# Eight sample rows projected in plain float32 from the raw weights, spread over four column tiles

## The chip, the cores and the metric

The kernel runs on one core of one Trainium2 chip. The metric is the device time of one execution in microseconds (us), the median over runs. TensorE (PE) multiplies matrices into PSUM, and PEld is its loading of the stationary operand. VectorE (DVE), ScalarE (ACT) and GpSimd (POOL) work on elements, and SyncE (SP) issues most DMAs. Each engine takes its instructions strictly in the order in which the program wrote them, and waits on semaphores.

## The reference, cut to what matters

The reference is one step of a one-layer decoder with parallel branches, for 1024 prompt rows and, with the same weights, 8 sample rows. Only its first product is touched here:

```python
h = rms_norm(x, norm1_g)                       # 1024 prompt rows + 8 sample rows, 1024 wide
z = h @ w_in + b_in                            # 1024 x 5376, all float32
u, va, q, k, vb, gate_a, gate_b = split(z)     # 512, 512, 3*256, 3*256, 3*256, 1024, 1024
q, k = rope(q), rope(k)                        # then dilated attention, three groups of 4 heads
```

After it come a spatial gate, attention in three groups (dilation 1, 4 and 16), two gated projections, w_o, a mixture of 32 experts and a last norm. The outputs are both sets of rows, the key and value rows, and the normalised v rows of the sample.

## The kernel before, in words

The kernel keeps the normed, transposed rows h^T in SBUF as a pair: `hh` (float32r, the rounded part) and `hl` (the rest), 1032 columns, of which the last 8 are the sample rows. w_in is taken in chunks of 256 columns (1 MB). The first stage has thirteen: v, q, k and va of group 0; v, q, k and va of group 1; v, q and k of group 2; then two chunks of u. Below they are called v0, q0, k0, va0, v1, q1 and so on. Each chunk is loaded into one of two slots of `raw`, and then split: ACT rounds it into `wh` (`split_hi`, L501), DVE subtracts to get `wl` (`split_lo`, L565). A product is three float32r matmuls for each of the eight slices of k: hi*hi, hi*lo and lo*hi.

The stage is a written-out list of steps (`STEPS`), one step for each chunk and row tile: steps 0 to 7 of a chunk are 128 prompt rows each, step 8 is the eight sample rows. `FIRST_STEP[c]` is the number of the first step of chunk c. A u chunk has six steps instead, in which the weights are stationary and 344 rows (the sample rows among them) stream. `project(i)` (L696) runs the 24 matmuls of a step into bank i % 2 of PSUM; ahead of it `wait_evicted` asks for the eviction of step i-2, and the first step of a chunk asks for its `wl`. The eviction (L628) is one DVE addition of the bias row, which writes to `zr`, `va`, `vn` or `rot`, by the kind of the chunk. For q and k, POOL then rotates the rows (L458 to L468), PE transposes them two steps later (L734) and ACT copies them (L535).

All engines walk the same steps, and in each iteration the order is fixed. The ones that matter here:

- DVE: `split_lo` where `SPLIT_AT` says so, then the eviction of step i, the copy of the weighted values of step i-2 (L635), the copy of half of the transposed probabilities of step i-1 (L640), masking of the scores of step i (L656) and their maximum (L660).
- ACT: `split_hi` where `SPLIT_AT` says so, then the u eviction, the q or k copy, the copy of transposed probabilities of step i-1 (L541), the four exponentials of step i (L548), the gelu of va rows of step i-1 (L556). Gelu and exponential change the function table each time (ACT_TABLE_LOAD).
- PE: the projection of step i, transposes of rotated rows of step i-2, the values product of step i-2 (L749, L752), transposes of probabilities of step i-1 (L764, L766), scores of step i (L779).
- SP: `load_chunk` (L358) where the list says so, then the row stores of step i-2 (`store_rows`, L384), each behind a wait for the rows, and the stores of attention records of step i-4.

Attention tile j of group g runs at step `FIRST_STEP[4 * g + 3] + 1 + j`: group 0 beside va0, group 1 beside va1, group 2 beside u. `load_chunk(c + 1)` stands at the first step of chunk c and waits for `wl` of the chunk that used the slot before (L361). The split of chunk c+1 stands one step after the first step of chunk c (L91):

```python
SPLIT_AT = [FIRST_STEP[c] + (6 if c == 0 else 1) for c in range(NC1)]
...
        for n, (st, mv) in enumerate(trio):          # project: hi*hi, hi*lo, lo*hi
            m = nc.tensor.matmul(dst, st, mv, start=(k == 0 and n == 0),
                                 stop=(k == KD - 1 and n == 2))
```

Two other places are used for comparison: the values of the cached sample attention (L1376), plain float32 products whose stationary operand has 4 columns, all at partition 0 of PSUM; and products that write to partitions 0 to 63 and 64 to 127 of a bank in turn, the spatial gate (L1349) and the experts (L2246).

Of the kernel before, what the change touches and what calls it, by code (L numbers as in the profile page):

```python
# [26 lines left out]
P = 128  # L27
D = 1024
KD = D // P
SEQ = 1024  # L30
NS = 8
TOK = SEQ + NS
NT = SEQ // P
TILES = NT + 1
# [23 lines left out]
CW = 256  # L58
# [8 lines left out]
CHUNKS = []  # L67
# [5 lines left out]
NC1 = len(CHUNKS)  # L73
# [7 lines left out]
STEPS = []  # L81
# [5 lines left out]
NSTEP = len(STEPS)  # L87
FIRST_STEP = [min(i for i, s in enumerate(STEPS) if s[0] == c) for c in range(NC1)]
FIRST_STEP.append(NSTEP)

SPLIT_AT = [FIRST_STEP[c] + (6 if c == 0 else 1) for c in range(NC1)]  # L91

ATT = [(g, j) for g in range(NG) for j in range(NT)]
ATT_AT = [FIRST_STEP[4 * g + 3] + 1 + j for g, j in ATT]
# [58 lines left out]
def build(nc, a, out):  # L153

    ctx = ExitStack()
    with ctx:
        front = []

        def sem(name):
            front.append(nc.alloc_semaphore(name))  # L160
            return front[-1]
# [46 lines left out]
        raw = r0("w_raw", [P, 2, KD, CW])  # L208
# [6 lines left out]
        def bank(i):  # L215
            return psum[:, i, :]
# [21 lines left out]
        r1 = Region(r1_at)  # L238
# [16 lines left out]

        zr = r1("z_rows", [P, 2, HW])
        rot = r1("rotated", [P, 3, HW])
        ropet = r1("rope_term", [P, 2, HW])

        rx = Region(u_at, r1b_at)  # L260
# [15 lines left out]
        s_hT = sem("h_transposed")  # L276
        s_hh = sem("h_hi_ready")
        s_hl = sem("h_lo_ready")
        s_w = [sem(f"w_chunk_in{i}") for i in range(2)]
        s_b = [sem(f"bias_chunk_in{i}") for i in range(2)]  # L280
        s_cs = sem("cos_sin_in")
# [54 lines left out]
        def wait_evicted(eng, i):  # L336

            if i in DPOS:
                eng.wait_ge(s_z, DPOS[i] + 1)
            else:  # L340
                eng.wait_ge(s_fm, i - len(EVICT_DVE) + 1)
# [8 lines left out]
        with nc.Block() as block:  # L350
            @block.sync
            def _(sp):
# [5 lines left out]
                def load_chunk(c):  # L358
                    kind, _, col = CHUNKS[c]
                    if c >= 2:  # L360
                        sp.wait_ge(s_wl, c - 1)  # L361
                    sp.dma_start(raw[:, c % 2], w_in_v[:, :, col:col + CW]).then_inc(s_w[c % 2], 16)
                    if c < NC1 and kind != "u":
                        if c >= 2:
                            sp.wait_ge(s_z, DPOS[FIRST_STEP[c - 1] - 1] + 1)
                        sp.dma_start(brow[:, c % 2, :], a["b_in"][0, col:col + CW].partition_broadcast(P)) \
                          .then_inc(s_b[c % 2], 16)
# [54 lines left out]
                for i in range(NSTEP + 3):  # L422
                    if i + 3 < TILES:
                        load_x(i + 3)
                    c = STEPS[i][0] if i < NSTEP else None
                    if i < NSTEP and i == FIRST_STEP[c]:
                        if 1 <= c and c + 1 <= NC1:
                            load_chunk(c + 1)
                    if 2 <= i < NSTEP + 2:
                        store_rows(i - 2)  # L430
                        c2, t2, _ = STEPS[i - 2]
                        if CHUNKS[c2][0] == "k" and t2 == 0:
                            load_values(CHUNKS[c2][1])
                    if i - 4 in AT_STEP:
                        store_record(AT_STEP[i - 4])
# [37 lines left out]
            def _(act):  # L473
                def h_hi(t):

                    r = rows(t)
                    act.wait_ge(s_hT, t + 1)
                    for half in range(2):
                        src = bank(3 + 2 * (t % 2) + half).rearrange("p (k q) -> p k q", k=4)[:, :, 0:r]
                        nc.scalar.copy(hh[:, 4 * half:4 * half + 4, t * P:t * P + r], src).then_inc(s_hh, 1)  # L480

                def norm_root(t):

# [75 lines left out]
            def _(dve):  # L559
# [39 lines left out]
                for i in range(NSTEP + 3):  # L599
# [4 lines left out]
                    if i in DPOS:  # L604
                        c, t, _ = STEPS[i]
                        kind, g, _ = CHUNKS[c]
                        r = rows(t)
                        dve.wait_ge(s_pj, i + 1)
                        dve.wait_ge(s_b[c % 2], 16 * (c // 2 + 1))
                        if kind in "qk":  # L610
                            if ROTPOS[i] >= 2:
                                dve.wait_ge(s_rope, ROTPOS[i] - 1)
                            dst = zr[0:r, ROTPOS[i] % 2, :]
                        elif kind == "va":
                            dst = va[0:r, t, g * CW:(g + 1) * CW]
                        elif t < NT:
                            if NT * g + t >= 4:
                                dve.wait_ge(s_vo[t % 4], 16 * v_stored(NT * g + t - 4))
                            dst = vn[:, t % 4, :]
                        else:  # L620
                            if RPOS[i] >= 3:
                                old = RING[RPOS[i] - 3]
                                if old in TPOS:
                                    dve.wait_ge(s_rT, TPOS[old] + 1)
                                if ring_stored(RPOS[old]):
                                    dve.wait_ge(s_ro[RPOS[i] % 3], 16 * ring_stored(RPOS[old]))
                            dst = rot[0:r, RPOS[i] % 3, :]
                        nc.vector.tensor_tensor(dst, bank(i % 2)[0:r, 0:CW], brow[0:r, c % 2, :],  # L628
                                                ALU.add).then_inc(s_z, 1)
                    if i + 2 < TILES:  # L630
                        h_lo(i + 2)
                    if i >= 2 and i - 2 in AT_STEP:
# [39 lines left out]
            def _(pe):  # L672
# [23 lines left out]
                def project(i):  # L696
                    c, t, j = STEPS[i]
                    kind, g, _ = CHUNKS[c]
                    if i < TILES:
                        pe.wait_ge(s_hl, 2 * (i + 1))  # L700
                    if i == 0:
                        pe.wait_ge(s_bcol, 1)
                    if i == FIRST_STEP[c]:
                        pe.wait_ge(s_wl, c + 1)
                    if i >= 2:
                        wait_evicted(pe, i - 2)
                    for k in range(KD):
                        H_, L_ = wh[:, c % 2, k], wl[:, c % 2, k]
                        if kind == "u":
                            dst = bank(i % 2)[:, 0:TC]  # L710
                            xs = (hh[:, k, j * TC:(j + 1) * TC], hl[:, k, j * TC:(j + 1) * TC])
                            H_, L_ = H_[:, t * P:(t + 1) * P], L_[:, t * P:(t + 1) * P]
                            trio = ((H_, xs[0]), (H_, xs[1]), (L_, xs[0]))
                        else:
                            dst = bank(i % 2)[0:rows(t), 0:CW]
                            xs = (hh[:, k, token_cols(t)], hl[:, k, token_cols(t)])
                            trio = ((xs[0], H_), (xs[0], L_), (xs[1], H_))
                        for n, (st, mv) in enumerate(trio):
                            m = nc.tensor.matmul(dst, st, mv, start=(k == 0 and n == 0),  # L719
                                                 stop=(k == KD - 1 and n == 2))  # L720
                    m.then_inc(s_pj, 1)
# [1633 lines left out]
```

## Time and profile before

| | |
|---|---|
| median of 3 runs | 1542.59 us (1542.18 to 1547.06) |
| the profiled execution | 1542.5 us |
| its span | 1540.5 us, 27691 instructions |
| PE busy | 1460.4 us (95%) |
| DVE, ACT, POOL busy | 622.5, 581.3, 267.4 us |
| first stage (this product and attention) | from 16 to 444 us of the span |

The span is the time from the first to the last recorded instruction of the profiled execution; the 2.0 us around it are start and end. A matmul's recorded duration holds its drain, which the next one covers, so what a matmul costs in a stream is the distance between two starts. A plain float32 matmul leaves two records in the trace, a float32r matmul or a transpose one.

### The profile page before, as it was taken

The numbers are of one execution on the slowest core, as the hardware profiler recorded it, in microseconds if no ns is written. First come the engines' busy times: TensorE is split into PE (matmuls) and PEld (weight loads), VectorE is DVE, ScalarE is ACT, GpSimd is POOL, SyncE is SP. The second block draws the span as 40 slices with busy tenths as digits, with TensorE's granted clock in tenths as the row PEclk, the third lists the DMA queues.
The fourth block names the chain that finished last, engine by engine and source line by source line (L and its number), as shares of the span: only waits on it lengthen the run. The fifth ranks groups of instructions, "written<-read, shape, count | busy, mean of one in ns | idle before, by whom it ended". The sixth has DMA issues, their size and how long they took to land.

```text
span 1540.5 us, 27691 instructions
## 1 busy us (share of the span) xinstructions
PE 1460.4 (95%) x8951; PEld 1028.0 (67%) x8952; DVE 622.5 (40%) x1063; ACT 581.3 (38%) x870; POOL 267.4 (17%) x399
## 2 busy tenths in 40 slices
PE   7999999999999999998999888889999999999976
PEld 6998998899999989998887633333333333333333
DVE  6325323621334444476465632333333122223327
ACT  5228315701941322253222254434433133334533
POOL 0460073037024001000000111111111111111110
PEclk9999999999999999999999899999999999999988
DMA  6221221132153545364442499999998476667978
GB/s 224 75 67 42 81 69 50 60 111 84 42 168 116 183 135 128 130 228 141 155 168 97 172 401 421 420 421 402 404 421 352 163 295 262 245 249 326 419 310 334
DMA packets 106210, 329.97 MB, mean 214 GB/s; under 512 B 15198, under 2 KB 60552, under 8 KB 81048
## 3 DMA queue, kind: packets, MB, share of 16 engines
q1 hardware_dynamic: 95112, 300.22, 51.9%
q0 software_dynamic: 8720, 20.27, 4.1%
q10 hardware_dynamic: 2304, 8.46, 1.4%
q8 instruction: 51, 0.84, 0.2%
q14 instruction: 23, 0.19, 0.0%
HBM read 294.52 MB, written 43.94 MB: 220 GB/s over the span
## 4 chain that ended last, share of the span: by engine, by line
PE 37%; DMA 11%; DVE 2%; issue 1%; ACT 1%; DVEq 0%; SPq 0%; ACTq 0%; POOLq 0%
PE psum L2246 17%; DMA expert_raw<-in_w_up_dram 10%; PE psum L2271 9%; PE psum L2145 7%; PE psum L2258 2%; PE psum L2231 1%; PE psum L2168 1%; DMA expert_raw<-in_w_down_dram 1%; PE psum L2156 0%; DMA second_rows<-expert_rows 0%; PE psum L2218 0%; DMA block_rows<-moe_input,slot_table 0%; DVE first_rows L2124 0%; DVE first_rows L2121 0%; ACT square_junk L1891 0%
## 5 line engine op out<-in xcount | busy, mean ns | idle before, releaser
L2246 PE MATMUL psum<-expert_weights,block_T 128*64 128x512 f32 x1568 | 357.1, 609 | 7.6 <-issue 7.3
L2246 PEld LDWEIGHTS psum<-expert_weights,block_T 128*64 128x64 f32 x1568 | 114.2, 140 | 211.4 <-issue 207.1
L1662 ACT COPY expert_weights<-expert_raw 128x2048 f32 (+1 forms) x96 | 182.4, 1901 | 183.2 <-issue 73.7
L719 PE MATMUL psum<-w_hi,h_T_hi 128*128 128x256 f32 (+1 forms) x792 | 228.5, 289 | 3.7 <-DVE h_T_lo L579 2.4
L719 PE MATMUL psum<-w_hi,h_T_lo 128*128 128x256 f32 (+1 forms) x792 | 221.8, 280 | 0.0
L719 PE MATMUL psum<-w_lo,h_T_hi 128*128 128x256 f32 (+1 forms) x792 | 221.8, 280 | 0.0
L1662 DVE COPY expert_weights<-expert_raw 128x2048 f32 (+1 forms) x96 | 117.8, 1227 | 223.0 <-issue 93.2
L2271 PE MATMUL psum<-expert_weights,hidden_T 128*64 128x512 f32 x784 | 179.9, 601 | 4.5 <-ACT expert_weights L1662 4.5
L719 PEld LDWEIGHTS psum<-w_hi,h_T_hi 128*128 128x128 f32 (+1 forms) x792 | 140.1, 177 | 10.9 <-issue 5.1
L719 PEld LDWEIGHTS psum<-w_hi,h_T_lo 128*128 128x128 f32 (+1 forms) x792 | 140.2, 177 | 2.5
L719 PEld LDWEIGHTS psum<-w_lo,h_T_hi 128*128 128x128 f32 (+1 forms) x792 | 140.2, 177 | 2.4
L942 PE MATMUL psum<-h_T_hi,w_hi 128*128 128x344 f32 x384 | 125.3, 326 | 0.9 <-PEq L350 0.9
L2271 PEld LDWEIGHTS psum<-expert_weights,hidden_T 128*64 128x64 f32 x784 | 55.4, 138 | 105.8 <-issue 98.3
L942 PE MATMUL psum<-h_T_lo,w_hi 128*128 128x344 f32 x384 | 122.7, 319 | 0.0
L942 PE MATMUL psum<-h_T_hi,w_lo 128*128 128x344 f32 x384 | 122.7, 319 | 0.0
L2037 DVE TENSOR_TENSOR hidden<-psum,silu_gate 64x512 f32<-64x512 f32 x49 | 33.4, 681 | 149.4 <-ACT silu_gate L1855 149.4
L1784 POOL DMA_INDIRECT expert_rows<-block_out,block_out_rows x49 | 54.9, 1120 | 219.1 <-DVE block_out L2046 219.1
L458 POOL TENSOR_TENSOR rope_term<-z_rows,cos_sin 128x256 f32<-128x256 f32 (+1 forms) x54 | 43.8, 812 | 248.3 <-issue 175.2
L942 PEld LDWEIGHTS psum<-h_T_hi,w_hi 128*128 128x128 f32 x384 | 72.2, 188 | 4.1 <-issue 3.8
L953 ACT COPY gate_logits_out<-psum 128x344 f32<-128x344 f32 x48 | 21.5, 447 | 140.9 <-PE psum L942 140.9
L942 PEld LDWEIGHTS psum<-h_T_hi,w_lo 128*128 128x128 f32 x384 | 72.2, 188 | 0.0
L942 PEld LDWEIGHTS psum<-h_T_lo,w_hi 128*128 128x128 f32 x384 | 72.2, 188 | 0.0
(294 smaller groups left out, 2214.1 us busy)
## 6 DMA issues: line engine op xcount, KB each, us to landing
expert_raw<-in_w_gate_dram SPq DMA_DIRECT2D x64, 1024.0 KB, 14.8
expert_raw<-in_w_up_dram SPq DMA_DIRECT2D x64, 1024.0 KB, 14.9
expert_raw<-in_w_down_dram SPq DMA_DIRECT2D x64, 1024.0 KB, 12.8
w_raw<-in_w_in_dram SPq DMA_DIRECT2D x21, 1024.0 KB, 6.4
gate_logits<-gate_logits_out ACTq DMA_DIRECT2D x16, 516.0 KB, 2.6
gate_logits_even<-gate_logits SPq DMA_DIRECT2D x8, 516.0 KB, 4.4
gate_logits_odd<-gate_logits SPq DMA_DIRECT2D x8, 516.0 KB, 4.4
x_in<-in_x_prompt_dram SPq DMA_DIRECT2D x8, 512.0 KB, 5.0
```

What stands on the lines that cost most here:

```text
L458: pool.tensor_tensor(t0, z, cosb, ALU.mult).then_inc(s_pool, 1)
L719: m = nc.tensor.matmul(dst, st, mv, start=(k == 0 and n == 0), stop=(k == KD - 1 and n == 2))
L942: m = nc.tensor.matmul(gate_bank(s), w_[:, c % 2, k, col], x_[:, k, tok], start=(k == 0 and i == 0), stop=(k == KD - 1 and i == 2))
L953: nc.scalar.copy(glo[:, f % 2, j * TC:(j + 1) * TC], gate_bank(s)).then_inc(s_gl, 1)
L1662: copy(wx[:, u], src).then_inc(s_uc[u], 1)
L1784: pool.indirect_dma_start(ys_halves, bass.IndirectOffsetOnAxis(ap=odx[:], axis=0), yb[:], None, bounds_check=4 * TOK - 1, oob_is_err=False ...
L2037: nc.vector.tensor_tensor(hid[:], psum[0:BLK, 0, :], sil[:], ALU.mult).then_inc(s_hd, 1)
L2145: m = nc.tensor.matmul(bank(2 * (t % 2) + half)[0:r, :], x_[:, t % 2, k, 0:r], w_[:, 2 * half:2 * half + 2, k, :], start=(k == 0 and i == ...
L2168: m = nc.tensor.matmul(bank(6)[0:r, 0:36], h2T[:, t % 2, k, 0:r], wr[:, k, :], start=(k == 0), stop=(k == KD - 1))
L2246: m = nc.tensor.matmul(psum[at:at + BLK, 0, :], x_, wx[:, 2 * m_ + u, 512 * k:512 * k + 512], start=(u == 0 and k == 0), stop=(u == 1 and ...
L2258: m = nc.tensor.transpose(bank(4)[:, k * BLK:(k + 1) * BLK], row_cols(hid, 2, k), ident[0:BLK, 0:BLK])
L2271: m = nc.tensor.matmul(psum[at:at + BLK, 5, :], hT[:, 2 * u + k], wx[:, 4 + u, cols], start=(u == 0 and k == 0), stop=(u == 1 and k == 1))
```

## The change

Nothing changes for the prompt rows and the u chunks. For the sample step of every v, q, k and va chunk (eleven steps):

- ACT writes an unrounded copy `hs` of the eight columns of h^T, in two copies at the start.
- PE runs eight plain float32 matmuls, with `hs[:, k]` (128 x 8) stationary and the raw weights moving, instead of 24 in float32r. Slice k goes to column tile k % 4, that is to PSUM partitions 32*(k % 4) to 32*(k % 4) + 7 of the same bank: four partial sums.
- DVE adds the four partial sums and the bias in four additions, each of which waits for the one before.
- The raw weights of a chunk are now read until its sample step. So the load into the same slot also waits for the end of that chunk (`s_pj`), and both the load and the split stand two steps later in the list (three steps into the chunk for the split) wherever the chunk before has a sample step. The split of q0 (`6 if c == 0`) stays.

```diff
--- before.py
+++ after.py
@@ -88,7 +88,15 @@
 FIRST_STEP = [min(i for i, s in enumerate(STEPS) if s[0] == c) for c in range(NC1)]
 FIRST_STEP.append(NSTEP)
 
-SPLIT_AT = [FIRST_STEP[c] + (6 if c == 0 else 1) for c in range(NC1)]
+
+
+def rows_last(c):
+
+    return 0 <= c < NC1 and CHUNKS[c][0] != "u"
+
+
+LOAD_AT = {FIRST_STEP[c] + 2 * rows_last(c - 1): c + 1 for c in range(1, NC1)}
+SPLIT_AT = [FIRST_STEP[c] + (6 if c == 0 else 1 + 2 * rows_last(c - 1)) for c in range(NC1)]
 
 ATT = [(g, j) for g in range(NG) for j in range(NT)]
 ATT_AT = [FIRST_STEP[4 * g + 3] + 1 + j for g, j in ATT]
@@ -255,6 +263,7 @@
 
         zr = r1("z_rows", [P, 2, HW])
         rot = r1("rotated", [P, 3, HW])
+        hs = r1("h_T_samples", [P, KD, NS])
         ropet = r1("rope_term", [P, 2, HW])
 
         rx = Region(u_at, r1b_at)
@@ -276,6 +285,8 @@
         s_hT = sem("h_transposed")
         s_hh = sem("h_hi_ready")
         s_hl = sem("h_lo_ready")
+        s_hs = sem("h_T_samples_ready")
+        s_sp = sem("sample_parts_added")
         s_w = [sem(f"w_chunk_in{i}") for i in range(2)]
         s_b = [sem(f"bias_chunk_in{i}") for i in range(2)]
         s_cs = sem("cos_sin_in")
@@ -359,6 +370,8 @@
                     kind, _, col = CHUNKS[c]
                     if c >= 2:
                         sp.wait_ge(s_wl, c - 1)
+                        if rows_last(c - 2):
+                            sp.wait_ge(s_pj, FIRST_STEP[c - 1])
                     sp.dma_start(raw[:, c % 2], w_in_v[:, :, col:col + CW]).then_inc(s_w[c % 2], 16)
                     if c < NC1 and kind != "u":
                         if c >= 2:
@@ -422,10 +435,8 @@
                 for i in range(NSTEP + 3):
                     if i + 3 < TILES:
                         load_x(i + 3)
-                    c = STEPS[i][0] if i < NSTEP else None
-                    if i < NSTEP and i == FIRST_STEP[c]:
-                        if 1 <= c and c + 1 <= NC1:
-                            load_chunk(c + 1)
+                    if i in LOAD_AT:
+                        load_chunk(LOAD_AT[i])
                     if 2 <= i < NSTEP + 2:
                         store_rows(i - 2)
                         c2, t2, _ = STEPS[i - 2]
@@ -478,6 +489,8 @@
                     for half in range(2):
                         src = bank(3 + 2 * (t % 2) + half).rearrange("p (k q) -> p k q", k=4)[:, :, 0:r]
                         nc.scalar.copy(hh[:, 4 * half:4 * half + 4, t * P:t * P + r], src).then_inc(s_hh, 1)
+                        if t == NT:
+                            nc.scalar.copy(hs[:, 4 * half:4 * half + 4, :], src).then_inc(s_hs, 1)
 
                 def norm_root(t):
 
@@ -625,8 +638,17 @@
                                 if ring_stored(RPOS[old]):
                                     dve.wait_ge(s_ro[RPOS[i] % 3], 16 * ring_stored(RPOS[old]))
                             dst = rot[0:r, RPOS[i] % 3, :]
-                        nc.vector.tensor_tensor(dst, bank(i % 2)[0:r, 0:CW], brow[0:r, c % 2, :],
-                                                ALU.add).then_inc(s_z, 1)
+                        if t < NT:
+                            nc.vector.tensor_tensor(dst, bank(i % 2)[0:r, 0:CW], brow[0:r, c % 2, :],
+                                                    ALU.add).then_inc(s_z, 1)
+                        else:
+                            done = 3 * sum(1 for s in EVICT_DVE if s < i and STEPS[s][1] == NT)
+                            nc.vector.tensor_tensor(dst, bank(i % 2)[0:r, 0:CW], brow[0:r, c % 2, :],
+                                                    ALU.add).then_inc(s_sp, 1)
+                            for q in range(1, 4):
+                                dve.wait_ge(s_sp, done + q)
+                                m = nc.vector.tensor_tensor(dst, bank(i % 2)[32 * q:32 * q + r, 0:CW], dst, ALU.add)
+                                m.then_inc(s_sp if q < 3 else s_z, 1)
                     if i + 2 < TILES:
                         h_lo(i + 2)
                     if i >= 2 and i - 2 in AT_STEP:
@@ -704,6 +726,15 @@
                         pe.wait_ge(s_wl, c + 1)
                     if i >= 2:
                         wait_evicted(pe, i - 2)
+                    if t == NT and kind != "u":
+                        if i < TILES:
+                            pe.wait_ge(s_hs, 2)
+                        for k in range(KD):
+                            q = k % 4
+                            m = nc.tensor.matmul(bank(i % 2)[32 * q:32 * q + NS, 0:CW], hs[:, k, :],
+                                                 raw[:, c % 2, k], start=(k < 4), stop=(k >= 4))
+                        m.then_inc(s_pj, 1)
+                        return
                     for k in range(KD):
                         H_, L_ = wh[:, c % 2, k], wl[:, c % 2, k]
                         if kind == "u":
```

## Rows read from the trace of the kernel before

**Rows 1.** The page: busy us (share of the span) xinstructions.

```profile
PE 1460.4 (95%) x8951; PEld 1028.0 (67%) x8952; DVE 622.5 (40%) x1063; ACT 581.3 (38%) x870; POOL 267.4 (17%) x399
```

**Rows 2.** Busy us by window, v1 and q1; granted clock, DMA share, GB/s last.

```profile
160.00:220.00 60.00, 60.00 (x511) 58.20 (x508) 16.09 (x27) 12.53 (x23) 22.29 (x36) 1.00 0.23 71
```

**Rows 3.** Timeline (start us, us, what): v1's sample step, q1's first matmul.

```profile
187.74 0.28 PE L719 MATMUL psum<-w_hi,h_T_hi 128*8 128x256 f32 x1
...
190.54 0.28 PE L719 MATMUL psum<-w_hi,h_T_hi 128*128 128x256 f32 x1
...
190.74 0.41 DVE L628 TENSOR_TENSOR rotated<-psum,bias_row 8x256 f32<-8x256 f32 x1 [2.38 <-PE psum L719]
```

**Rows 4.** Timeline of PE: eight plain float32 products in one column tile.

```profile
513.14 3.62 PE L1376 MATMUL psum<-cached_kv,sample_prob_T 128*4 128x256 f32 x16 [0.28 <-DVE sample_prob_T L1226]
...
516.69 0.42 PE L942 MATMUL psum<-h_T_hi,w_hi 128*128 128x344 f32 x1
```

**Rows 5.** Timeline of PE: plain float32 products in two column tiles.

```profile
460.64 1.09 PE L1349 MATMUL psum<-w_spatial_T,va 128*64 128x128 f32 x16
...
461.67 0.43 PE L942 MATMUL psum<-h_T_hi,w_hi 128*128 128x344 f32 x1
...
1061.80 0.65 PE L2246 MATMUL psum<-expert_weights,block_T 128*64 128x512 f32 x2
```

**Rows 6.** Timeline of SP's queue and ACT: a load, the split awaiting it.

```profile
186.40 0.45 SPq L362 DMA_DIRECT2D w_raw<-in_w_in_dram  x1
...
192.09 1.92 ACT L505 ACTIVATE w_hi<-w_raw 128x2048 fp32r<-128x2048 f32 x1 [22.72 <-DMA w_raw<-in_w_in_dram]
```

**Rows 7.** Timeline of k0: PE at steps 0 and 5; rotation; split.

```profile
78.56 0.37 PE L719 MATMUL psum<-w_hi,h_T_hi 128*128 128x256 f32 x1
...
80.81 0.73 POOL L468 TENSOR_TENSOR rotated<-rope_term 8x256 f32<-8x256 f32 x1
...
84.14 2.67 DVE L567 TENSOR_TENSOR w_lo<-w_raw,w_hi 128x2048 fp32r<-128x2048 f32 x1 [2.02 <-ACT w_hi L505]
...
93.66 0.36 PE L719 MATMUL psum<-w_hi,h_T_hi 128*128 128x256 f32 x1
```

**Rows 8.** Timeline of va0, steps 1 to 4: split, attention tiles 0 to 2.

```profile
111.44 2.29 DVE L567 TENSOR_TENSOR w_lo<-w_raw,w_hi 128x2048 fp32r<-128x2048 f32 x1 [2.01 <-ACT w_hi L505]
...
117.18 0.66 PE L764 MATMUL psum<-ident,prob 128*128 128x128 f32 x4 [1.48 <-ACT prob L548]
...
122.81 0.42 DVE L635 COPY record<-psum 128x256 f32<-128x256 f32 x1 [0.41 <-PE psum L749]
...
124.78 0.69 DVE L640 COPY prob_T<-psum 128x512 f32<-128x512 f32 x1 [1.55 <-PE psum L766]
124.91 0.42 ACT L556 ACTIVATE va<-va 128x256 f32<-128x256 f32 x1
...
125.86 1.29 DVE L656 SCALAR_TENSOR_TENSOR prob<-psum,mask_band 128x512 f32<-128x512 f32 x2 [0.38 <-PE psum L779]
127.18 1.22 DVE L660 TENSOR_REDUCE record<-prob 128x4 f32<-128x1024 f32 x1
128.43 0.51 ACT L548 ACTIVATE prob<-prob,record 128x256 f32<-128x256 f32 x1 [1.33 <-DVE record L660]
```

**Rows 9.** Timeline of va1: gelu, tile 2's exponential, its transposes.

```profile
263.88 0.42 ACT L556 ACTIVATE va<-va 128x256 f32<-128x256 f32 x1
...
266.08 0.40 ACT L548 ACTIVATE prob<-prob,record 128x128 f32<-128x128 f32 x1
...
268.96 0.61 PE L764 MATMUL psum<-ident,prob 128*128 128x128 f32 x4
```

**Rows 10.** Timeline of PE in the second u chunk: first matmuls of three steps.

```profile
417.76 0.42 PE L719 MATMUL psum<-h_T_hi,w_hi 128*128 128x344 f32 x1
...
423.65 0.42 PE L719 MATMUL psum<-h_T_hi,w_hi 128*128 128x344 f32 x1
...
429.85 0.42 PE L719 MATMUL psum<-h_T_hi,w_hi 128*128 128x344 f32 x1
```

## The prediction, before the change was run

> **What bounds the kernel now.** I read the page first: PE is busy for 95% of the span [rows 1]. A busy PE is not yet a bound, so next come the windows over the first stage: in v1 and q1 PE has no gap in 60 us, at a granted clock of 1.00, and DVE and POOL stand at a third or less [rows 2]. There a matmul saved is time saved. Then I read the timeline of the chunks that run beside attention, where it is otherwise: PE waits for exponentials (rows with the splits, below). In steady state in va0 a step is one circle: scores, mask and maximum on DVE, exponentials on ACT, transposes, next scores. PE fits its projection into that circle and gets nothing for a shorter one. The later stages wait for the end of this one (their loads stand behind it in SP's queue), so I take them to move along whole, the experts' stream of loads too.
>
> **The sum's base.** The profiled execution took 1542.5 us with a span of 1540.5, which is the median of the runs (1542.59) within 0.1.
>
> **Removed: the old sample step.** From its first matmul to q1's first is 190.54 - 187.74 = 2.80 us [rows 3], for 24 matmuls, as much as for 128 rows: the columns that stream set the price. The other ten are built alike.
>
> **Added: the new one.** The nearest price is eight plain float32 products of 256 columns in one column tile: 516.69 - 513.14 = 3.55 us [rows 4], or 0.222 for each of 16 records. Whether four tiles run side by side, no row shows. Two do: 16 records of 128 columns in two tiles, which one tile would take in half of 3.55, that is 1.78, go in 461.67 - 460.64 = 1.03 us, entry and exit included [rows 5]; half of 1.78 is 0.89, so both ends cost 0.14. In the experts' products two records have started within the first 0.45 us and no third, where a record of 512 columns fills its tile for 0.44, twice the 0.222 of half as many columns [rows 4, 5]: both tiles start at once. With four tiles the step is 3.55/4 + 0.14 = 1.03 us. Bounds: 0.89, and 3.55 + 0.14 = 3.69 if the tiles queue. I take 1.03, next to the two-tile row. Gain: 1.77 us.
>
> The Trainium skill, "TensorE: Matmul & The Clock Gate", section "Part 3: Packing small matmuls — row/col tiling", gives 2.38x for three column tiles, not 3x. By its ratio of 0.79 the step is an estimated 3.55/(4 x 0.79) + 0.14 = 1.26 us and the total 2 us higher; the trace's two-tile row has 0.89 of work as if nothing were lost, and I go by it.
>
> **Where the gain counts.** Nine of the eleven sample steps (v, q, k of three groups) stand in the gapless stretch: 9 x 1.77 = 15.9. In va0 the circle sets the pace: 0. In va1 every second tile has no previous block and a shorter circle: the four exponentials of tile 2 are over by 266.08 + 4 x 0.40 = 267.7, and PE comes to its transposes at 268.96 [rows 9], 1.3 later, from its own queue. The tile before the sample step is of that kind: about 1.2 of the 1.77 is to be had. Total gain 17.1.
>
> **Four additions instead of one.** An 8-row eviction takes 0.41 [rows 3]; four with 0.05 between are 1.85, ending 1.9 us into the next chunk. PE asks for this bank only with the second step, behind a full projection as long as the 2.80 [rows 3]: hidden. If DVE came more than 0.9 us late, each sample step would pay the excess.
>
> **hs.** Two small ACT copies ahead of the split of q0, where PE waits for DVE's lateness: 0.2 us each, 0.4 in all (0 to 0.6).
>
> **The load two steps later.** A load lands in 192.09 - 186.40 = 5.7 us [rows 6]. In v chunks ACT and DVE have nothing else to do by then. In q chunks SP reaches it behind two stores of v's sample rows, 2.8 us in; by the count that follows for k chunks it is split with some 0.7 us to spare. In k chunks SP reaches the load only after storing q's sample rows. Counted from k0's first step (78.56), their rotation ended at 81.54, 2.98 us in [rows 7]; with z later by 1.45 it ends at 4.4, the store makes the load's issue 4.9, it lands at 10.6. ACT then splits for 1.92 [rows 6], DVE for 2.67 [rows 7], to 15.3. DVE's queue has the eviction of step 3 behind that: 15.7. PE's step 5 asks for that bank at 93.66 - 78.56 = 15.1. Stall 0.6 to 0.7, in three chunks 2.0 (0.3 each with a shorter DVE split, 1.8 each if the load takes a microsecond more).
>
> **The split two steps later, beside attention.** This is the price that the few words don't show. In va0 the split stood at step 1, ahead of the first tile, and its DVE half, which ended at 113.73 ahead of the first mask, is why PE waited 1.48 us for the first exponentials [rows 8]. Of that, 1.3 is refunded (PE's own queue keeps the rest). Now it stands at step 3, in the circle. ACT comes to it after the gelu, at 125.33, in the old clock; rounds until 127.25; DVE, which waits for that ahead of everything else of the step, subtracts 2.29 to 129.55, then evicts (0.42), copies the record (0.42) and the half (0.69), masks (1.29), takes the maximum (1.22): with gaps, the exponentials start at 133.7 instead of 128.43 [rows 8]. Late by 5.3, less 1.3: **+4.0**. In va1, the same way: gelu done at 264.30, rounded by 266.2, subtracted by 268.5, then eviction, record, half, and mask and maximum at half of 1.29 and 1.22; with gaps, exponentials from 271.5 to 273.1, where the transposes began at 268.96 [rows 9]. PE's queue gives nothing back: +4.2 - 1.3 = **+2.9**. In u0 ACT has no gelu of rows ahead of the split, and PE sets the pace; the split of the next chunk stands in that position already, and its two steps last 5.89 and 6.20 us [rows 10]: **+0.3**. Bounds: 0 for each, if the order leaves a hole that I overlook, and 5.3, 4.2 and the DVE half's 2.3 if nothing is refunded or hidden. In v chunks the split comes to stand where DVE has room.
>
> **The sum.** -15.9 - 1.2 + 0.4 + 2.0 + 4.0 + 2.9 + 0.3 = -7.5: 1542.5 - 7.5 = **1535.0 us**.
>
> **Rivals.**
>
> Only neighbours overlap. If matmuls start strictly in order, the second record of a product holds up the next product, and four tiles give no more than two: 3.55/2 + 0.14 = 1.92. Gain 9 x 0.88 = 7.9 and 1.0 in va1, costs 9.6: +0.7, 1543.2 us. For it: no row has four tiles, and two tiles look alike in both cases at full pace. Against: the pair at the start [rows 5]. The same page of the Trainium skill says under the same heading that matmuls start and end strictly in program order; by that rule this is the outcome. Chance 0.12.
>
> The tiles queue (so also if the columns are not placed where the change says): 3.69 a step, 0.89 more than now. 9 x 0.89 = 8.0, some 1.7 in the two va chunks, costs 9.6: +19, 1562 us, slower. It decides from a step of about 1.7 us, where 9 x (2.80 - 1.73) = 9.6 is all spent. Against: rows 5. Chance 0.07.
>
> Held loads land late. Each microsecond beyond 5.7 costs 3 in the k chunks; at 9 us the sum is 3.3 x 3 = 9.9 higher: 1545. For it: the values' gather, 1 MB too, is issued just behind. Against: it is behind. Chance 0.07.
>
> The splits cost nothing, because ACT or DVE slips them into a wait: 7.2 lower, 1528. For it: DVE is busy a third. Against: both queues are in order, and everything the circle needs stands behind the split. Chance 0.07.
>
> **How the numbers follow.** The forecast has 0.67; its own range, from the bounds on step, stalls and splits, is 1530 to 1540. What this kernel's measurement can tell from no change is 0.3%, 4.6 us: faster means below 1538.0. Of the forecast's case four fifths lie there (0.53), and all of the cheap splits: 0.60. Same: the rest of the forecast and most of the first rival, 0.26. Slower: 0.14. For 8 in 10 the range takes in the first rival with a few us about it: 1529 to 1546.
>
> **What would show it.** Right: sample steps of about 1 us in q and k chunks, starts of the four tiles together; in k0, k1, k2 a gap below 1 us before step 5; in va0 steps 3 and 4 some 5 us longer and step 1 to 2 shorter by 1.3; no gap in v and q; the stages after 444 us shifted as a whole. Wrong: a step of 1.9 or more; PE waiting for z at a chunk's second step; a granted clock below 1.00 in the longer waits of va0, for which I have put nothing down.

## The result, and the profile after

| | before | changed |
|---|---|---|
| median (18 runs of each, same chips) | 1544.01 us (1542.18 to 1548.69) | 1540.46 us (1535.85 to 1543.53) |
| ratio to before | | 0.9972 (95%: 0.9962 to 0.9982) |
| the profiled execution | 1542.5 us | 1538.33 us |
| its span | 1540.5 us | 1536.4 us |

The change takes 0.28% off by the ratio: 4.3 us (3.6 by the two medians), where 7.5 were forecast. The traces say the same. The cached values' first plain product, the 513.14 of [rows 4], is a mark that lies behind the first stage (a row has start, duration, engine, line and what; in brackets stands how long the engine was idle before, and what released it):

```profile
508.83 3.62 PE L1407 MATMUL psum<-cached_kv,sample_prob_T 128*4 128x256 f32 x16 [0.28 <-DVE sample_prob_T L1257]
```

It is 4.31 earlier. So the difference of 4.1 between the spans is made in the first stage, and below every experiment has its mark.

The page's row of busy times hides what happened (it answers [rows 1]); the windows (busy us of PE, PEld, DVE, ACT and POOL, then granted clock, DMA share, GB/s) begin to show it. The third answers [rows 2]; before, the other three stood at 1.00 too.

```profile
PE 1454.1 (95%) x8863; PEld 1014.6 (66%) x8864; DVE 635.7 (41%) x1096; ACT 581.2 (38%) x872; POOL 263.8 (17%) x399
```

```profile
40.00:60.00 20.00, 17.82 (x148) 16.48 (x146) 7.68 (x15) 3.34 (x7) 4.49 (x8) 0.91 0.29 87
120.00:140.00 20.00, 15.48 (x112) 13.64 (x110) 10.68 (x15) 12.57 (x26) 0.00 (x0) 0.83 0.04 14
160.00:220.00 60.00, 60.00 (x520) 57.75 (x521) 20.08 (x34) 14.50 (x26) 20.58 (x36) 1.00 0.23 74
260.00:280.00 20.00, 16.48 (x115) 14.72 (x115) 12.91 (x23) 14.14 (x28) 0.00 (x0) 0.83 0.06 21
```

Three places of 20 us each have a lower clock: v0's end, va0, va1.

**The sample step** does what was forecast. The timeline of v1's, to be laid beside [rows 3]:

```profile
189.33 0.28 PE L750 MATMUL psum<-w_hi,h_T_lo 128*128 128x256 f32 x1
189.54 1.05 PE L734 MATMUL psum<-w_raw,h_T_samples 128*8 128x256 f32 x16
190.52 0.38 PE L750 MATMUL psum<-w_hi,h_T_hi 128*128 128x256 f32 x1
190.66 0.41 DVE L646 TENSOR_TENSOR rotated<-psum,bias_row 8x256 f32<-8x256 f32 x1 [0.59 <-PE psum L734]
191.10 1.33 DVE L650 TENSOR_TENSOR rotated<-psum,rotated 8x256 f32<-8x256 f32 x3
```

0.98 us, forecast 1.03. The same timeline cut off at 189.75 shows that four records have begun by then, and that together they last no longer than one:

```profile
189.54 0.40 PE L734 MATMUL psum<-w_raw,h_T_samples 128*8 128x256 f32 x4
```

The edges cost a little: 0.21 from the last float32r matmul to the first plain one, where matmuls stand 0.12 apart, and 0.22 instead of 0.12 behind the first matmul of q1. The Trainium skill, "TensorEngine Tiling (Array Packing)", "Key Properties", says that a change of tiling mode drains the engine; the trace agrees in so far as some 0.1 is lost on either side. That the tiling is the cause is not shown, least of all at the exit: behind two full-width transposes the first float32r matmul takes 0.20 too (63.02 to 63.22). The three further additions (1.33) lie beside q1's first matmuls.

**The load in k0** is held, lands and is split in time (timeline of SP's queue, ACT and DVE, for [rows 6, 7]; k0 begins at 76.61 here):

```profile
81.24 0.38 SPq L375 DMA_DIRECT2D w_raw<-in_w_in_dram  x1
86.66 1.92 ACT L518 ACTIVATE w_hi<-w_raw 128x2048 fp32r<-128x2048 f32 x1 [0.43 <-DMA w_raw<-in_w_in_dram]
88.61 2.29 DVE L580 TENSOR_TENSOR w_lo<-w_raw,w_hi 128x2048 fp32r<-128x2048 f32 x1 [2.55 <-ACT w_hi L518]
90.82 0.42 DVE L642 TENSOR_TENSOR z_rows<-psum,bias_row 128x256 f32<-128x256 f32 x1
```

**The split in va0** (timeline, for [rows 8]). The first row is the refund: tile 0's transposes wait 0.24 instead of 1.48. Then the split runs ahead of tile 2, and PE waits twice, for the copied half and for the exponentials:

```profile
112.28 0.66 PE L795 MATMUL psum<-ident,prob 128*128 128x128 f32 x4 [0.24 <-ACT prob L561]
...
120.34 1.90 ACT L518 ACTIVATE w_hi<-w_raw 128x2048 fp32r<-128x2048 f32 x1
122.27 2.29 DVE L580 TENSOR_TENSOR w_lo<-w_raw,w_hi 128x2048 fp32r<-128x2048 f32 x1 [5.68 <-ACT w_hi L518]
125.92 0.41 PE L780 MATMUL psum<-v_group,prob_T 128*128 128x64 f32 x2 [1.98 <-DVE prob_T L662]
128.31 0.51 ACT L561 ACTIVATE prob<-prob,record 128x256 f32<-128x256 f32 x1 [4.30 <-DVE record L682]
130.43 0.47 PE L795 MATMUL psum<-ident,prob 128*128 128x128 f32 x1 [2.54 <-ACT prob L561]
132.33 2.08 PE L810 MATMUL psum<-k_T,q_T 64*128 64x256 f32 x8
```

What comes behind the waits is slow. From tile 2's transposes to the next scores is 1.90 us and these scores take 2.08; one tile earlier, of the same size, it was 1.02 (118.76 to 119.78) and 1.13. The windows of those microseconds have the reason, a granted clock of 0.50, that is 1.2 GHz. The first of them, at 0.94, puts the fall at about 127.8, just as the second wait begins: only the first one lies ahead of it.

```profile
126.00:128.00 2.00, 1.89 (x16) 1.75 (x16) 1.97 (x3) 0.00 (x0) 0.00 (x0) 0.94 0.19 68
128.00:130.00 2.00, 0.00 (x0) 0.00 (x0) 0.93 (x3) 1.70 (x7) 0.00 (x0) 0.50 0.09 33
130.00:132.00 2.00, 1.57 (x8) 1.57 (x8) 0.00 (x0) 1.97 (x4) 0.00 (x0) 0.50 0.10 34
132.00:134.00 2.00, 2.00 (x10) 1.19 (x8) 0.69 (x1) 1.65 (x3) 0.00 (x0) 0.50 0.00 0
134.00:136.00 2.00, 2.00 (x15) 1.66 (x14) 1.51 (x3) 0.32 (x1) 0.00 (x0) 0.85 0.00 0
```

**va1** repeats it (for [rows 9]), and the windows from 268 to 274 stand at 0.50:

```profile
261.66 2.29 DVE L580 TENSOR_TENSOR w_lo<-w_raw,w_hi 128x2048 fp32r<-128x2048 f32 x1 [4.93 <-ACT w_hi L518]
265.31 0.41 PE L780 MATMUL psum<-v_group,prob_T 128*128 128x64 f32 x2 [2.47 <-DVE prob_T L662]
268.33 1.12 PE L795 MATMUL psum<-ident,prob 128*128 128x128 f32 x4 [1.05 <-ACT prob L561]
269.38 2.08 PE L810 MATMUL psum<-k_T,q_T 64*128 64x256 f32 x8
```

**v0**, whose step I had counted among the gapless ones, stands behind a wait for the last of h^T, in both kernels (the first row is from the trace of before). There the clock stayed at 1.00. Here it fell behind the wait, and the step and some dozen matmuls after it ran slower:

```profile
48.83 0.28 PE L719 MATMUL psum<-w_hi,h_T_hi 128*8 128x256 f32 x1 [1.99 <-DVE h_T_lo L579]
```

```profile
48.70 1.40 PE L734 MATMUL psum<-w_raw,h_T_samples 128*8 128x256 f32 x16 [2.17 <-DVE h_T_lo L592]
```

```profile
50.00:52.00 2.00, 2.00 (x13) 1.98 (x10) 1.67 (x4) 0.00 (x0) 0.00 (x0) 0.50 0.32 107
```

Last, in u0 the step that holds the split got 0.56 longer (6.44, where it was 5.88, from 400.07 to 405.95):

```profile
395.19 0.42 PE L750 MATMUL psum<-h_T_hi,w_hi 128*128 128x344 f32 x1
401.63 0.42 PE L750 MATMUL psum<-h_T_hi,w_hi 128*128 128x344 f32 x1
```

From the shift of every step against the trace of before, the sum by its own terms:

| term | forecast | in the trace |
|---|---|---|
| eight sample steps of v1, v2 and of q and k | -14.2 | -13.4 (1.64 to 1.69 each) |
| v0's sample step | -1.8 | -0.15 |
| hs | +0.4 | +0.2 |
| stalls in the k chunks | +2.0 | 0 |
| split in va0 | +4.0 | +5.4: refund 1.24, exponentials 4.8 late, low clock 1.8 |
| split in va1 | +2.9 | +4.4: refund 1.25, transposes 3.9 late, low clock 1.75 |
| va1's sample step | -1.2 | -1.0 |
| split in u0 | +0.3 | +0.56 |
| start of the stage | 0 | -0.3 |
| sum | -7.5 | -4.3 |

### The profile page after: what moved, and what is told of

Its sections match the earlier page's. It is cut to its first block, busy times and chain, and to the rows that moved or that the text cites. A ratio compares the mean times of both kernels' runs of the same rounds, so it can differ in the third digit from the quotient of the medians.

```text
span 1536.4 us, 27562 instructions
## 1 busy us (share of the span) xinstructions
PE 1454.1 (95%) x8863; PEld 1014.6 (66%) x8864; DVE 635.7 (41%) x1096; ACT 581.2 (38%) x872; POOL 263.8 (17%) x399
## 4 chain that ended last, share of the span: by engine, by line
PE 38%; DMA 11%; DVE 2%; issue 1%; ACT 1%; SPq 0%; ACTq 0%; DVEq 0%; POOLq 0%
PE psum L2277 17%; DMA expert_raw<-in_w_up_dram 10%; PE psum L2302 9%; PE psum L2176 7%; PE psum L2289 2%; PE psum L2262 1%; PE psum L2199 1%; DMA second_rows<-expert_rows 1%; PE psum L2187 0%; DMA expert_raw<-in_w_down_dram 0%; PE psum L2249 0%; DMA block_rows<-moe_input,slot_table 0%; ACT expert_weights L1693 0%; DVE second_rows L2163 0%; DMA expert_rows<-block_out,block_out_rows 0%
## 5 line engine op out<-in xcount | busy, mean ns | idle before, releaser
L750 PE MATMUL psum<-w_hi,h_T_hi 128*128 128x256 f32 x704 | 205.2, 292 | 0.5 <-DVE h_T_lo L592 0.4
L750 PE MATMUL psum<-w_lo,h_T_hi 128*128 128x256 f32 x704 | 198.5, 282 | 0.0
L750 PE MATMUL psum<-w_hi,h_T_lo 128*128 128x256 f32 x704 | 198.4, 282 | 0.0
L750 PEld LDWEIGHTS psum<-w_hi,h_T_hi 128*128 128x128 f32 x704 | 133.8, 190 | 7.0 <-issue 5.8
L750 PEld LDWEIGHTS psum<-w_lo,h_T_hi 128*128 128x128 f32 x704 | 133.8, 190 | 0.0
L750 PEld LDWEIGHTS psum<-w_hi,h_T_lo 128*128 128x128 f32 x704 | 133.7, 190 | 0.0
L469 POOL TENSOR_TENSOR rope_term<-z_rows,cos_sin 128x256 f32<-128x256 f32 (+1 forms) x54 | 39.7, 734 | 250.8 <-issue 186.2
```

The source lines that it names most:

```text
L469: pool.tensor_tensor(t0, z, cosb, ALU.mult).then_inc(s_pool, 1)
```

## The experiments

The theory: the steps of the sum are right but for the stalls, and what is missing is the clock, 1.2 GHz for some microseconds behind PE's waits in v0, va0 and va1, about 5 us in all. Rivals: the splits themselves cost that much, the held loads do, or the matmuls in four tiles hold something up. Times are medians; ratios are to the kernel before, run beside it on the same chip. The kernel before had its mark at 513.14.

| run | time, us | ratio to before (95%) | mark |
|---|---|---|---|
| changed kernel | 1540.46 | 0.9972 (0.9962 to 0.9982) | 508.83 |
| loads and splits late, old matmuls | 1554.27 | 1.0067 (1.0045 to 1.0089) | 525.69 |
| k chunks the old way | 1535.74 | 0.9944 (0.9924 to 0.9964) | 505.53 |
| third slot, splits at the old places | 1534.11 | 0.9931 (0.9909 to 0.9953) | 503.95 |
| changed, with identity products | 1535.13 | 0.9939 (0.9921 to 0.9957) | 503.87 |
| all in one tile | 1564.68, one run | | 535.11 |
| two tiles | 1544.05, one run | | 515.47 |
| third slot, early splits, identity products | 1525.35 | 0.9879 (0.9856 to 0.9902) | 496.13 |
| the same once more | 1524.99 | 0.9882 (0.9865 to 0.9899) | 495.84 |
| the same without identity products | 1527.38 | 0.9899 (0.9878 to 0.9919) | 496.85 |
| changed kernel, twice more | 1538.27 and 1538.55, one run each | | 508.90 and 508.40 |
| kernel before, once more | 1543.12, one run | | 512.91 |

**Loads and splits late, matmuls of the sample step as before.**

```diff
-                        if t < NT:
+                        if t < NT + 1:
...
-                    if t == NT and kind != "u":
...
-                        m.then_inc(s_pj, 1)
-                        return
```

> The loads and splits stand where the change puts them, but the sample steps stay as before: 24 float32r matmuls, one addition. Theory (the split two steps later breaks into the circle of attention, and the wait that it makes lowers the granted clock): no gain anywhere, and 7 to 11 us more than before: in va0 about 3.5 net of the refund, in va1 2.7, in u0 0.5, and 1.8 more in each of va0 and va1 if the clock falls to half there as it did in the changed kernel. The k chunks have no gap. Rival (raw weights held make loads late): 2 us or more in the k chunks, ahead of step 5. Rival (the missing gain was lost in the sample steps themselves): within 2 us of before.

Measured: 9.4 more than before by the medians, and the mark 12.6 later, more than the 7 to 11 expected, which had left out v0. By the shift of the steps va0 lost 6.0, va1 4.1 and v0 1.6, and the clock fell in all three; the k chunks and the sample steps lost nothing. So the late loads and splits, without what they are good for, cost about what the changed kernel loses on its way from the gain of the steps to the result, and late landing loads have no part in it.

**The k chunks the old way**: their sample steps in float32r, and so the load and the split in va0, va1 and u0 at their old places.

```diff
-    return 0 <= c < NC1 and CHUNKS[c][0] != "u"
+    return 0 <= c < NC1 and CHUNKS[c][0] not in ("u", "k")
```

> The sample steps of the three k chunks stay as before (24 matmuls, raw weights not held), so the loads and splits that stand beside attention come back to their old places; v, q and va chunks as in the change. Theory: six sample steps at 1.66 less each and about 1.0 in va1 make 11 less than before, 9.5 if v0 again loses its gain to the clock; va0, va1 and u0 as long as before, clock 1.00 there. Rival (attention is slowed by something else of the change, such as the four additions or the held va weights): va0 and va1 still some 5 us longer each, and the total above before.

Measured: 9.1 under before, 4.3 better than the changed kernel by the ratios. Three k steps at 1.68 (5.0) are given away, and with the mark 3.3 earlier 8.3 comes back: beside attention the late split costs more than the three short steps bring. In one point the expectation missed: the clock, to be 1.00 in va0, fell at its end (0.58 and 0.57 in the two windows from 158 to 162) behind a wait of 1.84, and 1.3 was lost there.

**A third slot**, in space that the u chunks need only later, so that loads and splits go back to their old places and all eleven steps stay short.

```diff
-LOAD_AT = {FIRST_STEP[c] + 2 * rows_last(c - 1): c + 1 for c in range(1, NC1)}
-SPLIT_AT = [FIRST_STEP[c] + (6 if c == 0 else 1 + 2 * rows_last(c - 1)) for c in range(NC1)]
+LOAD_AT = {FIRST_STEP[c]: c + 1 for c in range(1, NC1)}
+SPLIT_AT = [FIRST_STEP[c] + (6 if c == 0 else 1) for c in range(NC1)]
...
+        raw3 = Region(u_at, r1b_at)("w_raw_third", [P, KD, CW])
```

> The whole change, with a third slot for raw weights in space that u uses only later: loads and splits at their places of before. Theory: the nine sample steps in full (1.65 each) and 1.0 in va1, less 0.2 for hs: 15.5 us less than before, 14 if v0 loses its gain to the clock; no attention step longer than before. Rival (the four additions or the column tiles cost beyond their own step): less than 9 us gained.

Measured: 10.7 under before, short of what was expected. The late splits were not all. The clock fell in three places here as well: at v0's end, at va0's end, where PE now comes sooner to the exponentials behind the shortened sample step, and at va1's first tile, whose load lands late now that the chunk begins sooner. Timeline of PE with the two waits, and the window behind the first:

```profile
155.15 0.33 PE L803 MATMUL psum<-ident,prob 128*128 128x128 f32 x1 [1.84 <-ACT prob L569]
...
251.51 1.12 PE L803 MATMUL psum<-ident,prob 128*128 128x128 f32 x4 [3.52 <-ACT prob L569]
```

```profile
156.00:158.00 2.00, 2.00 (x10) 1.47 (x10) 0.69 (x1) 1.97 (x4) 0.00 (x0) 0.50 0.56 185
```

**The changed kernel with identity products in PE's waits.** The products are not read. This separates the wait, which stays, from the clock.

```diff
+                def warm(n, to):
+                    for _i in range(n):
+                        nc.tensor.matmul(bank(to)[:, 0:P], ident[:], ident[:], start=True, stop=True)
...
+                WARM_1 = {8: (7, 8), FIRST_STEP[3] + 4: (2, 8), FIRST_STEP[7] + 4: (2, 9)}
+                WARM_2 = {FIRST_STEP[3] + 4: (2, 9), FIRST_STEP[7] + 4: (2, 3)}
```

> The changed kernel, with products of the identity that nobody reads put into three waits of PE: 8 ahead of v0's sample step, 17 around the values product of step 4 of va0, 12 in step 4 of va1. Theory (the clock): granted clock 1.00 in all three places, step 4 of va0 1.8 us shorter and of va1 1.6 shorter than in the changed kernel, v0 and q0's first step 1.5 shorter: 4 to 5 us less than the changed kernel, 8 to 9 less than before. Rival (the waits cost what they last, the clock nothing): as the changed kernel or up to 1 us longer.

Measured: the mark is 4.96 earlier than the changed kernel's, the ratio 0.0033 (5.1 us) lower. Timeline of PE in va0: 18 records of identity products fill the wait, the transposes come 1.0 before the scores and not 1.90, and the scores take 1.14 again. The windows are at 1.00:

```profile
126.31 2.23 PE L720 MATMUL psum<-ident 128*128 128x128 f32 x18
129.02 0.33 PE L808 MATMUL psum<-ident,prob 128*128 128x128 f32 x1 [0.48 <-ACT prob L561]
...
130.04 1.14 PE L823 MATMUL psum<-k_T,q_T 64*128 64x256 f32 x8
```

```profile
40.00:60.00 20.00, 19.61 (x176) 18.62 (x175) 8.19 (x16) 4.54 (x9) 5.47 (x10) 1.00 0.27 87
120.00:140.00 20.00, 19.33 (x160) 17.77 (x159) 13.21 (x19) 13.64 (x27) 0.00 (x0) 1.00 0.06 21
260.00:280.00 20.00, 18.33 (x153) 16.47 (x152) 13.10 (x27) 15.50 (x37) 0.00 (x0) 1.00 0.08 29
```

That shows the missing term and its size, at the three places together, and the intervals of the two ratios do not overlap. How much of it the products brought in v0 stays open: a profile further down shows 1.00 there without them.

**All slices in one column tile; slices in two tiles.** Only the dealing and the number of additions change.

```diff
-                            q = k % 4
+                            q = 0
...
-                            q = k % 4
+                            q = k % 2
```

> The changed kernel with all eight slices of the sample product in column tile 0 and one addition; loads and splits as the change has them. If the four tiles are what shortens the step, it takes 3.55 + 0.14 = 3.7 us where the changed kernel's took 0.98 (16 records 0.22 apart): 2.7 more in nine steps and about 2.5 in va1, so about 26 more than the changed kernel and about 20 to 24 more than the kernel before (ratio 1.013 to 1.016). If the tiles had no part in it, because the fewer instructions or the small stationary operand gave the gain, the step stays near 1 us and the time near the changed kernel's. The records of the trace then stand 0.06 apart.

> The changed kernel with the slices dealt to two column tiles (k % 2) and two additions. If tiles add up one by one, the step takes 3.55/2 + 0.14 = 1.9 us: 0.9 more than the changed kernel's in nine steps and in va1, about 9 more in all and within 4 to 6 of the kernel before (ratio 1.003). If only the two records of a neighbouring pair overlap, two tiles are as good as four and the time is the changed kernel's, with a step of about 1 us. If four tiles are needed for any overlap, the step is 3.7 and the time that of the run with one tile.

v1's sample step and q1's first matmul in the timeline of PE, one tile and then two:

```profile
198.69 3.62 PE L734 MATMUL psum<-w_raw,h_T_samples 128*8 128x256 f32 x16
202.24 0.39 PE L750 MATMUL psum<-w_hi,h_T_hi 128*128 128x256 f32 x1
```

```profile
191.17 1.90 PE L734 MATMUL psum<-w_raw,h_T_samples 128*8 128x256 f32 x16
193.00 0.39 PE L750 MATMUL psum<-w_hi,h_T_hi 128*128 128x256 f32 x1
```

3.55, 1.83 and 0.98 us for one, two and four tiles: 1.94 and 3.6 times as fast. The marks follow, 26.3 and 6.6 after the changed kernel's. With one tile the change is a loss of 20 us; with two it gives nothing, as the rival "only neighbours overlap" had it. The Trainium skill, "TensorE: Matmul & The Clock Gate", "Part 3: Packing small matmuls — row/col tiling", gives 2.38x for three column tiles; by the same share of the ideal, four would give 3.2x, an estimate by that page of the Trainium skill. The runs have 3.6, and they decide. From the rule of the Trainium skill there, that matmuls start and end in program order, I had made the rival of pairs; the four records that have begun together by 189.75 exclude it.

**A version meant to be faster than both:** the third slot, the loads four steps earlier, the split of the chunk after va0 and va1 ahead of the first attention tile, and 24 identity products where the third slot's trace had waits.

```diff
+SPLIT_AT = [FIRST_STEP[c] + (6 if c == 0 else 0 if c in (3, 7) else 1) for c in range(NC1)]
+RAW_AT = {FIRST_STEP[c] - (4 if c > 1 else 0): c + 1 for c in range(1, NC1)}
...
+                WARM = {FIRST_STEP[3] + 2: 4, FIRST_STEP[3] + 8: 8, FIRST_STEP[7] + 2: 4}
...
+                    if i == 8:
+                        warm(8, 7)
```

> A third slot for the raw weights, so that loads are issued four steps before the chunk and the splits stand at the old places, for the chunks after va0 and va1 one step earlier still (ahead of the first attention tile); and extra products of the identity, whose result nobody reads, where the run with the third slot showed PE waiting: 8 ahead of v0's sample step, 4 and 8 in va0, 4 in va1. If the waits and the lower clock behind them are all that ate the gain, the time is the kernel before's less 10 gains of 1.7 (17) and less 1 to 3 in the va chunks: 1525 to 1528 (ratio 0.987 to 0.990), with a granted clock of 1.00 in every window of the first stage. If the extra products cost their own length (24 of about 0.06 at full clock, 1.5 in all) and the clock falls elsewhere, it stays at that of the third slot, 1534.

> The version with the third slot, the early splits and the 24 identity products once more, on the same chip as the run without them, so that the two can be set beside each other: 1524 to 1527, mark at 496.1.

Measured: 1525.35 and 1524.99, ratios 0.9879 and 0.9882, the best of all; the mark is 17.0 earlier than before's.

**The same without identity products.**

> The version with the third slot and the early splits, without the 24 extra identity products. If the lower clock behind PE's waits is what they keep away, PE now waits some 2 us ahead of v0's sample step and 1.5 to 2 at the places of va0 and va1 where they stood, windows of 0.50 come back there, and each costs 1.4 to 1.8: 4 to 7 more than the version with them, 1529.5 to 1532.5, and the first plain products of the cached values start 4 to 7 later than 496.1. If the early loads and splits alone gave the gain and the products are only ballast, the time is 1524 to 1526 and the mark at 495 to 496.

Both expectations missed. The mark is only 0.7 to 1.0 later and the median 2.4 higher, with intervals that overlap. In its profile the clock fell once, behind the wait at va0's end; behind the longer one in v0 it did not, and v0's step took 1.05 with its drain, not 1.40. Its waits in the timeline of PE, and the window behind the second:

```profile
48.85 1.05 PE L754 MATMUL psum<-w_raw,h_T_samples 128*8 128x256 f32 x16 [2.18 <-DVE h_T_lo L606]
...
152.75 0.33 PE L817 MATMUL psum<-ident,prob 128*128 128x128 f32 x1 [1.84 <-ACT prob L575]
```

```profile
154.00:156.00 2.00, 2.00 (x10) 1.18 (x8) 0.69 (x1) 1.97 (x3) 0.00 (x0) 0.50 0.52 179
```

So most of the 17, the gain of the short steps, is there without the products: the slot and the early splits take away most of the waits that ate it. And a wait of some 2 us does not always cost the clock.

**The changed kernel and the one before, profiled again**, to see which falls recur.

> The changed kernel, profiled once more, because the version with the third slot and no extra products kept a granted clock of 1.00 through a wait of 2.18 us ahead of v0's sample step, where the changed kernel fell to 0.50 behind a wait of 2.17. If the waits alone decide, the windows 40 to 60, 120 to 140 and 260 to 280 show 0.91, 0.83 and 0.83 again and the first plain products of the cached values start at 508.8. If something that differs from execution to execution has a part in it, v0 (one wait) falls in some profiles and not in others, which moves the mark by 1.5 to 507.3, while va0 and va1 (two waits close together) fall in each; if it decides there too, one of these windows comes back at 1.00 and the mark is 1.75 earlier for each.

> The same, in a second execution: 508.8 and the same three windows if the waits alone decide; a mark between 503.8 and 507.3 and one or more of these windows at 1.00 if not.

> The kernel before, profiled once more: it has a wait of 1.99 us ahead of v0's sample step and none beyond 1.5 in va0 and va1. If the waits alone decide, the granted clock is 1.00 in every window of the first stage and the mark at 513.1; if something else has a part, the window 40 to 60 may show 0.91 here as well and the mark 514.6.

The first repeats the changed kernel's picture: 0.91, 0.83, 0.83, mark 508.90. The second doesn't: the same wait in v0 leaves the clock at 1.00, and v0's step is worth 1.66, as the other steps are. The mark is still 508.40 and not the 507.3 or less that was expected for such a case.

```profile
48.77 1.05 PE L734 MATMUL psum<-w_raw,h_T_samples 128*8 128x256 f32 x16 [2.18 <-DVE h_T_lo L592]
```

For this run loses 1.35 where the other two lose nothing, at va0's end, behind a wait of 1.84 that all three have:

```profile
158.40 0.33 PE L795 MATMUL psum<-ident,prob 128*128 128x128 f32 x1 [1.84 <-ACT prob L561]
```

```profile
160.00:162.00 2.00, 2.00 (x11) 1.35 (x8) 1.19 (x3) 1.82 (x3) 0.00 (x0) 0.50 0.89 247
```

In va0 and va1, where two waits follow each other, it fell in all three, each time before the second was over. The kernel before kept 1.00 in the first stage in both of its profiles, with 1.99 and 2.00 us of waiting in v0.

## Why the prediction was wrong, step by step

The direction was right and the size was not: 4.3 us of a forecast 7.5. The likeliest time, 1535.0, is 3.3 below the profiled execution that its sum was made for and 5.5 below the median; of these 5.5, 1.4 is in the base, since the kernel before has a median of 1544.01 in the longer comparison and 1542.59 in the runs I started from. The result lies in the range and in the band that I had called no change, to which I had given 0.26.

- **The step that failed** is the one named at the end and priced at nothing: the granted clock behind the longer waits. It cost 1.8 in va0, 1.75 in va1 and 1.5 in v0, and the run with identity products got 5 back. In va0 and va1 it belonged into the sum beside each split, since my own working made PE wait there for copies and exponentials that came 4 to 5 us late. In v0 the wait was there to be read in the trace of before; I put that step among the nine in the gapless stretch, though the gapless window shown was v1 and q1 [rows 2]. Whether the clock falls there changes from execution to execution.
- **Stalls in the k chunks**, 2.0 forecast, did not come. The load was issued 4.6 us into k0 (4.9 by my count), landed in 5.4 (5.7), and the DVE half took 2.29, not the 2.67 of [rows 7]. The eviction ended at 14.6, half a microsecond ahead of PE's asking at 15.1. This mistake hid 2.0 of the first one: that the result is not further off is luck.
- **The sample step**, 0.98 against 1.03, and the four tiles at once: right, and the runs with one and two tiles bear out the scaling that the sum used. The gain per step was 1.64 to 1.69, not 1.77, because of the edges beside the step, whose share before it and behind it I had put into the step alone.
- **The splits beside attention**: the mechanism was right, the exponentials late by 4.8 (5.3 forecast) and the transposes of va1 by 3.9 (4.2), the refunds 1.24 and 1.25 (1.3). Without the clock the two terms would have been 3.6 and 2.65, against 4.0 and 2.9.
- **hs, the four additions, va0's own sample step (nothing), va1's (1.0 of 1.2), u0, the shift of the later stages as a whole**: right within 0.3.
- **The rivals.** Tiles that queue and tiles that overlap in pairs are excluded by the timeline of v1's step; late landing loads by the load in k0; splits that cost nothing by va0.

## What to carry to other kernels

Price a wait that a change adds to TensorE twice: its own length, and the work behind it at half clock (1.3 to 1.8 us here where the clock fell), and read from windows of 2 us whether it falls. A buffer that is held longer moves its refill, and the refill's follow-up work may land in the tightest loop of the kernel: here the same short steps gave some four times the gain once an extra slot and early splits stood beside them (the mark 17.0 earlier, with the identity products, against 4.3). Small products of a few rows were cheap in four column tiles, 0.98 us against 3.55 in one, with some 0.1 to be counted at either edge.

## What the runs showed of the hardware that was not expected

- The granted clock does not follow from the length of the last wait alone. Behind 2.17 and 2.18 us in v0 it fell to 0.50 in two profiles of the changed kernel and stayed at 1.00 in the third; behind 1.84 at va0's end it was the other way round in the same three. Over all runs that had these waits and no identity products in them, it fell in v0 in six profiles of nine and at va0's end in four of seven. What else decides was not settled. It may be one source of the 7.7 us over which the changed kernel's runs spread, but the kernel before, without such falls in its profiles of this stage, spreads over 6.5, and the stage from 750 to 1050 us also differs, 0.93 to 0.95 in profiles of either kernel.
- Plain float32 with 8 stationary columns reaches 3.6 times in four column tiles, with about 0.1 us lost at each edge between these and full-width float32r matmuls.
